# Eight-core hybrid encoder step: front, solve, unit order and buffers redone, up stage in pairs of units

### What does this kernel compute?

```python
xn   = rmsnorm(x, norm1_g)
proj = xn @ w_in                    # [b_a | c_a | x_a | q k v | z | beta | alpha | gate_a | gate_b]
y_a  = (b_a * causal_conv(c_a * x_a, w=3)) @ w_a_out
q, k, v = split(silu(causal_conv(qkv, w=4)));  q, k = l2norm(q) * HEAD_K ** -0.5, l2norm(k)
g, beta = -exp(a_log) * softplus(alpha + dt_bias), sigmoid(beta)
# gated delta rule in chunks, per head
A   = strict_lower(k @ k.T * exp(gc_i - gc_j) * beta)
sol = solve(I + A, [v * beta, k * beta * exp(gc)])           # unit lower triangular
U   = w_v - w_k @ S;  o = q_g @ S + P @ U;  S = S * exp(g_last) + k_t.T @ U
y_b = (rmsnorm(o, onorm_g) * silu(z)) @ w_b_out
h   = x + (sigmoid(gate_a) * y_a + sigmoid(gate_b) * y_b) @ w_o
y   = h + square(relu(rmsnorm(h, norm2_g) @ w_up)) @ w_down
out = rmsnorm(y, final_g)           # with the last conv rows and the states S
```

### Which lines change?

- Front: x and the first k/v weights arrive in cuts; three products of zeros run on TensorE ahead of the data. The squares of x and their sum move from GpSimd to ScalarE and VectorE. The projection onto beta and alpha (gates), which followed as a block of its own, is multiplied inside the loop over the arriving x slices.
- k/v stage: the remainders of the k/v weights and the core's own normalised rows move from GpSimd to VectorE; two convolution accumulators for one; other order of steps.
- Solve: ScalarE packs the diagonal blocks and GpSimd masks them in the ticks, so one transpose stands for four; e1 and e2 multiply 32x32 blocks in place of masked 128x128 ones, e3 loses its transposes, the masked block matrices that GpSimd and VectorE wrote go; ScalarE and VectorE place the blocks.
- Units: other numbers of units between the steps; weight remainders 5 ahead in 6 buffers (3 ahead in 5), fewer of them on GpSimd; w_o results are read straight from PSUM.
- Up stage: results of two units are read, squared and split as one; 8 PSUM banks in turn for 4; four units for two begin together. The squares of h are folded by halves on GpSimd in three spread steps, and one product sums them where eight did.
- End: all but the last squares are summed on GpSimd; 20 spare products on TensorE; the output leaves in two parts by two queues.

```diff
-OP_AFTER = (19, 21)
+OP_AFTER = (20, 22)
+N_WARM = 3
...
-FIRST_TICK = 14
-OWN_AT = 12
+FIRST_TICK = 15
+OWN_AT = 20
 CONVO_AT = 0
-REST_AT = 0
+REST_AT = 1
+EARLY_REST = 4
...
-FILL = (2, 2, 2, 1, 1, 1, 1, 1, 1, 1, 1)
-SOLVE_END = 1
+CUMULATED_AT = 6
+FILL = (2, 2, 2, 2, 2, 1, 1, 1, 1, 1, 1)
+SOLVE_UNITS = (2, 2, 2, 2, 2, 2, 2, 2, 1, 0)
+SOLVE_END = 2
+ROOTS_AT = 8
...
-EARLY = {"wo": (2, 6), "up": (2, 6)}
-NSPLIT, AHEAD = 5, 3
-SPLIT_AFTER = (41, 42, 43)
+EARLY = {"wo": (2, 6), "up": (4, 5)}
+NSPLIT, AHEAD = 6, 5
+NA = 5
...
+FIRST_BANKS = (0, 1, 2, 3, 7, 4)
+TURN_BANK = 6
+SSQ_BANK, ROW_BANKS, ROW_REST = 5, (5, 6), (7, 384)
...
+FOLD_AT = (8, 14, 20)
+OUT_PARTS = ((0, 5), (5, KD))
+N_SPARE = (12, 8)
...
+UP_BANKS = (0, 1, 4, 5, 6, 7, 2, 3)
+UP_PAIRS = TF // 2
...
-        merging = n < N_MIX + KD + AHEAD
-        e = lo_pool if n % (2 if merging else 3) == 0 else lo_dve
+        at_row, at_up = N_MIX + NSPLIT <= n < N_MIX + KD + AHEAD, N_MIX + KD + AHEAD <= n < N_MIX + KD + TF
+        e = lo_pool if at_row and n % 3 == 0 or at_up and n % 6 == 0 else lo_dve
...
+        if n not in (1, 2):
+            steps.append(("kv", n))
         if n == 3:
-            steps += [("gates1", 0), ("rows", 0), ("conv", 0)]
+            steps += [("hi", 2), ("rest", 2), ("gates1", 0), ("turn", 0), ("gates", 0), ("gates", 1), ("gates", 2)]
+        if n == 4:
+            steps += [("rows", 0), ("gates", 3)]
+        if n == 5:
+            steps += [("conva", 0), ("conv", 0), ("hi", 3), ("late", 0), ("rest", 3), ("convo", 0), ("conva", 1)]
...
+            def gate_products(g, k):
+                a, b = GROUPS[g]
+                for n, x in enumerate((x_hi, x_lo)):
+                    done = mm(ps[:, BA_BANK[g], 0:b - a], w8c[:, k, :], x[:, k, a:b], start=(k == 0 and n == 0),
+                              stop=(k == KD - 1 and n == 1))
+                return done
+            def gates_of(k):
+                for g in range(3):
+                    done = gate_products(g, k)
+                    if k == KD - 1:
+                        done.then_inc(ba_done, 1)
+            def front_products():
+                pe.wait_ge(set_up, 2)
+                for n in range(N_WARM):
+                    done = mm(ps[:, 7, :], w8c[:, n, :].bitcast(F32), w8c[:, 0:4, :].bitcast(F32), start=True, stop=True)
+                done.then_inc(warmed, 1)
+                for k in range(KD):
+                    if k == 0:
+                        pe.wait_ge(kvw_lo_done, 1)
+                        pe.wait_ge(x_lo_done, 1)
+                        kv_products(0, 0, 0, kv_bank(0))
+                        pe.wait_ge(x_lo_done, 2)
+                        for g in (1, 2):
+                            kv_products(0, g, 0, kv_bank(g))
+                        continue
+                    if k == 2:
+                        pe.wait_ge(kvw_lo_done, 2)
+                    pe.wait_ge(x_lo_done, k + 2)
+                    if k == KD - 1:
+                        gates_of(k - 1)
...
+                    for a, b in PAIRS:
+                        done = mm(ps[b:b + QP, 2, h * QP:(h + 1) * QP], an[a:a + QP, c, h, b:b + QP],
+                                  inv_t[a:a + QP, H * c + h, :], start=True, stop=True)
...
+                for h in range(H):
+                    done = mm(ps[QP:2 * QP, 3, (H + h) * QP:(H + h + 1) * QP], in1[0:QP, c % 2, h, :],
+                              inv[0:QP, H * c + h, :], start=True, stop=True)
...
-                    nc.tensor.transpose(ps[0:n, 6, h * n:(h + 1) * n], tt[0:n, c % 4, h, 0:n], ident[0:n, 0:n])
-                for h in range(H):
-                    done = mm(ps[0:n, 6, (H + h) * n:(H + h + 1) * n], an[n:P, c, h, 0:n], tt[n:P, c % 4, h, n:P],
+                    done = mm(ps[0:n, 6, h * n:(h + 1) * n], an[n:P, c, h, 0:n], tt[n:P, c % 4, h, n:P],
...
+                    pe.wait_ge(h_folded, 3)
+                    pe.wait_ge(*released[max(m for m in range(job_of["dn", 0]) if bank_of(m) == 4)])
+                    mm(ps[:, 4, 0:OWN], ones, hsq[:, 0, :], start=True, stop=True).then_inc(mlp_ssq, 1)
...
+                spare(N_SPARE[0])
+                last_sums()
+                spare(N_SPARE[1])
...
+                    for h in range(H):
+                        done = fn(ksq[0:n, h, :], ps[0:n, 4, h * P:(h + 1) * P], ACT.Square,
+                                  accum_out=gate["kss"][0:n, c, h:h + 1])
...
-                        nc.scalar.copy(lo_t[:, m % 2, :], ps[:, bank, OWN:2 * OWN]).then_inc(part_act, 1)
+                        nc.scalar.copy(lo_t[:, :, :], ps[:, bank - 1:bank + 1, OWN:2 * OWN]).then_inc(part_act, 1)
...
+                def add_square(k):
+                    dve.wait_ge(sq_done, k + 1)
+                    if k > 1:
+                        dve.wait_ge(sums_d, k - 1)
+                    tensor(sum_d[:, :], squares[:, 0, :] if k == 1 else sum_d[:, :], squares[:, k, :], ALU.add).then_inc(sums_d, 1)
...
+            def kv_rest(f):
+                dve.wait_ge(kv_done, 3 * (f - 1))
+                split_kv(f, 0, D, f + 2)
+            def own():
+                here = slice(OWN0 - HALO, NX)
+                tensor(xn[:, :, :], x_hi[:, :, here].bitcast(F32), x_lo[:, :, here].bitcast(F32), ALU.add).then_inc(xn_sum, 1)
+                dve.wait_ge(xn_sum, 1)
+                dve.wait_ge(rbc_done, 2)
+                tensor(xn[:, :, :], xn[:, :, :], rbc[:, None, here].to_broadcast([P, KD, NOWN]), ALU.mult).then_inc(xn_done, 1)
...
+                    solve_step(nc.vector.transpose(inv_rows[:, :, :].rearrange("p i c -> p c i"),
+                                                   packed[:, :, :].rearrange("p s c -> p c s")))
...
-                tensor(tt[:, c % 4, :, :], heads(3, P, P), dxt[:, c % 2, :, :], ALU.add).then_inc(t1_done, 1)
+                if c == 0:
+                    dve.wait_ge(tt_zero, 1)
+                for a, b in PAIRS:
+                    done = nc.vector.tensor_copy(tt[b:b + QP, c % 4, :, a:a + QP],
+                                                 ps[b:b + QP, 3, 0:H * QP].rearrange("p (h c) -> p h c", h=H))
...
-                    tensor(wo_t[:, m, :], ps[:, bank, 0:OWN], lo_t[:, m, :], ALU.add).then_inc(dve_read, 1)
-                    dve.wait_ge(*released[job])
-                    both(hh[:, i, :], wo_t[:, m, :], 0.5, x_res[:, i, :], ALU.mult, ALU.add).then_inc(h_done, 1)
+                    both(wo_t[:, m, :], ps[:, bank, OWN:2 * OWN], 0.5, x_res[:, i, :], ALU.mult, ALU.add).then_inc(x_added, 1)
+                    dve.wait_ge(x_added, i + 1)
+                    both(hh[:, i, :], ps[:, bank, 0:OWN], 0.5, wo_t[:, m, :], ALU.mult, ALU.add).then_inc(h_done, 1)
...
+                    tensor(up_s[:, :, :], ps[:, bank - 1:bank + 1, 0:OWN], lo_t[:, :, :], ALU.add).then_inc(up_read, 1)
                     dve.wait_ge(*released[job])
-                    if i >= 3:
-                        dve.wait_ge(hid_lo, i - 2)
-                    both(hid[:, i % 3, :], up_s[:, m, :], 0.0, up_s[:, m, :], ALU.max, ALU.mult).then_inc(sq_hid, 1)
+                    if pair > 1:
+                        dve.wait_ge(hid_lo, pair - 1)
+                    both(hid[:, pair % 2, :, :], up_s[:, :, :], 0.0, up_s[:, :, :], ALU.max, ALU.mult).then_inc(sq_hid, 1)
...
-                for k in range(4):
-                    pool.wait_ge(x_in[k], 16)
-                    tensor(squares[:, k, :], x_raw[:, k, :], x_raw[:, k, :], ALU.mult).then_inc(sums_p, 1)
-                    n_sums += 1
-                    if k:
-                        pool.wait_ge(sums_p, n_sums)
-                        tensor(sum_p[:, :], squares[:, 0, :] if k == 1 else sum_p[:, :], squares[:, k, :], ALU.add).then_inc(sums_p, 1)
-                        n_sums += 1
...
-                tensor(kvw_lo[:, f % 2, :], kvw[:, f % 2, :], kvw_hi[:, f % 2, :].bitcast(F32), ALU.subtract
-                       ).then_inc(kvw_lo_done, 1)
...
+                    if i in FOLD_AT:
+                        fold = FOLD_AT.index(i)
+                        half = 4 >> fold
+                        pool.wait_ge(*((h_folded, fold) if fold else (hsq_done, KD)))
+                        tensor(hsq[:, 0:half, :], hsq[:, 0:half, :], hsq[:, half:2 * half, :], ALU.add).then_inc(h_folded, 1)
+                    for pair in delayed(i // 2, UP_PAIRS) if i % 2 else ():
+                        pool.wait_ge(hid_hi, pair + 1)
+                        f = slice(2 * pair, 2 * pair + 2)
+                        tensor(hidc[:, f, 1, :], hid[:, pair % 2, :, :], hidc[:, f, 0, :].bitcast(F32), ALU.subtract).then_inc(hid_lo, 1)
```

More of the change, by code:

```diff
@@ L58 @@
 COL_GB = COL_GA + D
-C_ID, C_ONE, C_LOW, C_UP, C_BLK_LOW, C_BLK_UP, C_OFF = (n * P for n in range(7))
-C_END = 7 * P
+C_ID, C_ONE, C_LOW, C_UP, C_UNDER = (n * P for n in range(5))
+C_END = 4 * P + QP
 V_G1, V_G2, V_FG = 0, KD, 2 * KD
@@ L194, in plan @@
             tick += 1
+        if g == 2 and 1 < f < EARLY_REST:
+            steps += [("hi", f + 2), ("rest", f + 2)]
         if g == 2 and f:
```

(106 more changed lines are left out.)

510 lines of the change are left out of this document (275 added, 235 removed).

### Where does the old version spend its time?

How to read it: one execution, slowest core, us unless ns; L and a number is a source line. 1 busy time by engine, 2 the same in 40 slices (tenths; PEclk the granted TensorE clock), 3 DMA queues, 4 the chain that set the end, 5 groups by cost and what they waited for, 6 DMA issues and landing times.

```text
span 500.4 us, 10217 instructions; the slowest of 8 cores (496.0 to 500.4 us)
## 1 busy us (share of the span) xinstructions
PE 443.5 (89%) x3385; PEld 426.9 (85%) x3385; DVE 343.4 (69%) x579; ACT 193.6 (39%) x356; POOL 227.1 (45%) x231
## 2 busy tenths in 40 slices
PE   0579999599999999899999998996799999999993
PEld 0579899599999999799999877996799899999992
DVE  1991478879997888865555456668787778557662
ACT  3720322133533233113131222244666666655640
POOL 3951222615461255198562003137587776433430
PEclk9998999979999999999999999989899999999997
DMA  7910111011030787443121265627677777767641
GB/s 201 310 44 0 44 44 43 0 44 43 1 126 7 208 277 255 162 169 128 43 86 43 86 217 169 208 89 212 196 230 250 245 246 225 256 216 247 223 158 47
DMA packets 21775, 72.52 MB, mean 145 GB/s; under 512 B 2904, under 2 KB 4060, under 8 KB 21724
## 3 DMA queue, kind: packets, MB, share of 16 engines
q1 hardware_dynamic: 21724, 71.87, 44.4%
HBM read 70.69 MB, written 1.17 MB: 144 GB/s over the span
## 4 chain that ended last, share of the span: by engine, by line
PE 49%; DVE 22%; issue 8%; DMA 7%; POOL 6%; ACT 5%; SPq 2%; DVEq 1%; ACTq 0%; POOLq 0%
PE ps L616 12%; PE ps L927 7%; PE ps L907 6%; DMA w_ring<-w_units 4%; DMA kv_raw<-w_kv 3%; POOL w_lo L1739 3%; DVE acc L1324 3%; POOL hidden L1775 3%; PE ps L928 3%; DVE inv_rows L1378 2%; DVE inv_part L1376 2%; DVE hidden_sq L1563 2%; ACT w_hi L1121 2%; PE ps L901 2%; PE ps L647 2%
## 5 line engine op out<-in xcount | busy, mean ns | idle before, releaser
L616 PE MATMUL ps<-x_hi,kv_hi 128*128 128x348 f32 (+1 forms) x192 | 64.7, 337 | 20.7 <-DVE kv_lo L1223 15.2
L1739 POOL TENSOR_TENSOR w_lo<-w_ring,w_hi 128x1024 fp32r<-128x1024 f32 x24 | 57.9, 2413 | 48.6 <-ACT w_hi L1121 47.6
L1121 ACT CAST w_hi<-w_ring 128x1024 fp32r<-128x1024 f32 x68 | 70.9, 1048 | 14.7 <-DMA w_ring<-w_units 10.0
L1482 DVE TENSOR_TENSOR w_lo<-w_ring,w_hi 128x1024 fp32r<-128x1024 f32 x44 | 59.2, 1354 | 19.9 <-ACT w_hi L1121 19.8
L927 PE MATMUL ps<-h_scaled,w_hi 128*128 128x288 f32 x256 | 65.5, 343 | 6.0 <-DVE h_scaled L1491 4.0
L907 PE MATMUL ps<-xn,w_ring 128*128 128x144 f32 (+1 forms) x512 | 67.3, 289 | 1.6 <-DVE o_pt L1449 1.2
L927 PE MATMUL ps<-hidden,w_hi 128*128 128x288 f32 x256 | 64.7, 342 | 3.1 <-POOL w_lo L1739 1.7
L907 PEld LDWEIGHTS ps<-xn,w_ring 128*128 128x128 f32 x512 | 64.5, 190 | 2.5 <-issue 2.3
L616 PE MATMUL ps<-x_lo,kv_hi 128*128 128x348 f32 (+1 forms) x192 | 62.9, 328 | 0.0
L616 PE MATMUL ps<-x_hi,kv_lo 128*128 128x348 f32 (+1 forms) x192 | 62.9, 328 | 0.0
L928 PE MATMUL ps<-hidden,w_lo 128*128 128x144 f32 x256 | 57.8, 231 | 0.0
(11 more groups left out here) (269 smaller groups left out, 868.6 us busy)
## 6 DMA issues: line engine op xcount, KB each, us to landing
w_ring<-w_units SPq DMA_DIRECT2D x108, 512.0 KB, 4.6
x_raw<-x_t SPq DMA_DIRECT2D x8, 520.0 KB, 10.3
kv_raw<-w_kv SPq DMA_DIRECT2D x8, 512.0 KB, 3.8
w_over_a<-w_units SPq DMA_DIRECT2D x4, 512.0 KB, 7.1
kv_raw<-w_units SPq DMA_DIRECT2D x2, 512.0 KB, 3.8
x_res<-x_t SPq DMA_DIRECT2D x1, 576.0 KB, 7.3
y_t<-y_sb SPq DMA_DIRECT2D x2, 288.0 KB, 2.3
w_over_hi<-w_units SPq DMA_DIRECT2D x1, 512.0 KB, 4.5
```

Of the source, the lines that this page charges most:

```text
L616: done = mm(ps[:, bank, 0:b - a], y[:, s, w], x[:, k, a:b], start=(k == 0 and n == 0), stop=(k == KD - 1 and n == 2))
L1121: nc.scalar.copy(sw_hi[m % NSPLIT][:, :], slot_of(n)).then_inc(hi_act, 1)
L1482: tensor(sw_lo[m][:, :], slot_of(n), sw_hi[m][:, :].bitcast(F32), ALU.subtract).then_inc(lo_dve, 1)
L1739: tensor(sw_lo[m][:, :], slot_of(n), sw_hi[m][:, :].bitcast(F32), ALU.subtract).then_inc(lo_pool, 1)
```

### How fast was the old version?

| what | value |
|---|---|
| time, median of 2 runs | 503.88 us (503.17 to 504.59) |
| profiled execution: its time, its span on the slowest core | 501.95 us, 500.4 us |
| TensorE busy, instructions | 443.5 us (89%), 3385 |
| VectorE, ScalarE, GpSimd busy | 343.4, 193.6, 227.1 us |
| TensorE busy in 0 to 12.5 us, 12.5 to 25 us and 25 to 37.5 us | 0.00, 7.21 and 9.59 us |
| TensorE busy in 487 to 500.4 us (13.4 us) | 5.15 us |
| TensorE's longest wait in 56 to 215 us: for half_onorm, the last write of the gate arithmetic | 5.7 us |
| GpSimd, w_lo of 128x1024 (24 of 68) against VectorE (44 of 68), mean of one | 2413 ns, 1354 ns |
| VectorE inv_rows, the four block transposes before the solve | 8.04 us of the chain, from 169.29 us |
| TensorE e1 (L731) and e2 (L739) in 212 to 310 us | 8.5 and 8.4 us |
| memory read | 70.69 MB, 144 GB/s over the span; 236 and 233 GB/s in 425 to 450 and 450 to 475 us |

### Faster or slower?

Run time went down by 8.7%.

The kernel after takes 459.77 us (median of 11 runs, 457.6 to 462.17). Against the kernel before the ratio is 0.913, with a 95% interval of 0.9096 to 0.9164: 44 us less, from 503.88 us. Some executions had one die at a lower clock; they are left out of every comparison here.

A forecast was written before the change was run, and what follows sets the result against it. The prediction took TensorE to bound nearly every stage (443.5 of 500.4 us busy). Its terms, 15 + 4 + 5 + 9 + 1.7 + 1.3 = 36 us, gave 468 us, range 456 to 482.

The forecast's parts named there:

- e2: Group of products in the solve's triangular inverse, 8.4 us of TensorE work; smaller blocks were to help save about 5 us.
- Front and k/v stage: Start of the kernel: 15 us from quicker x_lo and gate products moved into waits, 4 us from earlier gate arithmetic.
- x_lo would fall to about 1.4 us: Front, VectorE: with GpSimd's sums gone, each x_lo was expected near 1.4 us, from 2.6 us.
- the discount on the k/v stage: k/v stage: most of a 5.7 us wait should go, but VectorE takes over kv_lo and own rows, leaving 4 us.
- The gate products under the x loop: Front: gate products, 6.83 and 2.74 us alone on the chain, move into TensorE's waits; part of the 15 us.
- Solve and recurrence: Triangular solve under units on TensorE: smaller blocks and no transposes should save about 5 us.
- Last stages: w_o and w_up: deeper weight buffers, paired reads and eight banks return 9 us; eight sums becoming one, 1.7 us.
- room for 16 in w_o and w_up: w_o and start of w_up at w_down's rate: room for 98 more products, 12 us; with the rest of w_up about 16.
- The end: End of the kernel: a gain of 1 to 2 us, entered in the sum as 1.3 us.
- The way to 505 us: k/v stage and w_up: VectorE, busy 343.4 us and given more, becomes the limit, eating later gains: about 505 us.

### Why was the prediction right, and where it was short?

The prediction was 468 us, within 456 to 482; measured were 459.77 us. The direction and the mechanism held, and the gain was undersized: 36 us forecast and 44 measured.

The main cause of the outcome: wide work was taken off GpSimd while VectorE works. With four squares of x and their three sums put back on GpSimd alone the kernel took 471.2 us, 9 us more by its ratio to the kernel before (0.931 against 0.913), and with GpSimd's old share of the weight remainders of the last stages alone 468.6 us, 9 to 10 us more. k/v remainders and own rows on GpSimd are worth about 6 more, by difference of runs. That is some 25 of the 44 us. Three things carry it. A VectorE instruction with two inputs in SBUF was held up beside one of GpSimd that reads SBUF: 64 columns took 1.94 us in place of 0.22 and ended 0.09 us after GpSimd's. TensorE, which got x more slowly, stayed longer at a granted clock of 1.2 GHz, to 25.1 us in place of 17.0, an estimated 4 of the 9 us that the squares cost. And GpSimd itself needs 2559 ns for a remainder that VectorE does in 1311. In the last stages the shares of the first and the third were not separated.

Point by point:

- Front and k/v stage: 15 + 4 us forecast, 23.1 measured. That x_lo would fall to about 1.4 us was right (1.30). The step that failed is the discount on the k/v stage, "but VectorE takes over kv_lo and the own rows". The takeover brought time and did not cost it: the 24 convolution taps on VectorE take 1388 ns each with it (1590 before), and 1692 when the k/v remainders and own rows are back on GpSimd with the squares, against 1391 with the squares alone. VectorE took on 20 more remainders of w, six of k/v, four more adds (not the seven that the prediction has, as it did three before) and the own rows, and its busy time fell from 343.4 to 313.3 us; only some 12 of these 30 us are the block transposes that were dropped and the sums of squares of k that ScalarE does now. With the squares, the k/v remainders and the own rows on GpSimd and the gate products behind the x loop, the last k/v product started at 153.75 us, not 135.95, and the kernel took 479.5 us. The prediction had no term for the clock.
- The gate products under the x loop (6.83 and 2.74 us on the chain before) were counted in the 15 us. As a block behind the loop they make the last k/v product start only 3.0 us later (463.7 us in all). The x_lo gain and the filled waits were in part the same time: only 3.1 of the block's 7.62 us had fitted into waits.
- Solve and recurrence: 5 us forecast, 4.2 measured. The triangular inverse did shrink on TensorE, by 9.1 us (31.0 to 21.9), and about half came back as time. TensorE's idle time there stayed the same (7.0 and 7.1 us); other products took more, the unit products on xn 67.2 us for 65.0 and products of the chunk matrices 2.4 for 0.7. That the forecast is near the measured figure is in part luck. This part was read from the two traces and not isolated.
- Last stages: 9 + 1.7 us forecast, 15.85 measured (6.55 + 7.8 + 1.5). The prediction saw room for 16 in w_o and w_up and took 9; 14.35 of it came back. The term was mis-sized because it priced buffers, paired reads and banks, and left out GpSimd's share. That share alone, put back, took w_up from 65.9 to 72.85 us, which is 6.95 of its 7.8. w_o's 6.55 us hardly depend on share, depth and banks (1.8 us back with all three undone). Up to the first w_up product TensorE of the kernel before waits for mixed_split, h_scaled and two weight remainders, and its granted clock is 0.92 on six of eight cores, against 1.00 after, where none of these waits shows:

```profile
PE ps L927 <- DVE mixed_split L1487: 2.0, 1, 2.0
PE ps L927 <- DVE h_scaled L1491: 1.2, 1, 1.2
PE ps L927 <- DVE w_lo L1482: 0.9, 1, 0.9
PE ps L927 <- POOL w_lo L1739: 0.8, 1, 0.8
```

The other 4.0 us of waits for h_scaled fall at the start of w_up (0.4 after). Whether the results read straight from PSUM or another part of the change removed them stays open. Paired reads in w_up were not run alone either.
- The end: 1.3 forecast, 0.9 measured, with 20 spare products and two output queues.
- The way to 505 us, a VectorE that becomes the limit, did not occur: in 335 to 360 us, one of its fullest stretches, VectorE is busy 23.22 of 25 us, and TensorE still 24.68.

The sum was off by 8 us in one direction. As far as the runs show, both large misses have one root: work on GpSimd was left out of the price, though it slowed VectorE, and with it TensorE. VectorE's busy time before the change was taken as work, when a part of it was waiting for another engine.

### What carries over to other kernels?

If an engine's instruction of one shape has different durations in different stretches, look at what runs beside it before counting its busy time as load. Moving wide two-input work from GpSimd to an already busier VectorE can lower the load of both: with twelve wide instructions moved back to GpSimd (and the squares of x with them) VectorE was busy 320.6 us and GpSimd 156.9, against 313.3 and 109.6 with the twelve on VectorE. Here it paid where TensorE waited for VectorE's result. A wait taken away at the start can also bring the full clock earlier, so look at the granted clock beside the waits. And two fixes for the same wait do not add: after the first, price the second anew.

### What did the runs show of the hardware?

- Products of zeros on TensorE ahead of the data (4.58 us of them, from 2.21 us) bought little. On the slowest core TensorE sat idle for 2.80 us behind them, and the first 15 k/v products took 0.28 us each. The kernel before, where none ran ahead, began at the same pace. On four of the eight cores the first three k/v products did follow each other at 0.16 to 0.24 us, with a granted clock of 1.00. Then TensorE waited for x_lo, and the next products came at 0.29 us each (on one of the four after six more fast ones and another wait).
- 32x32 blocks in f32: the 128 instructions of e1, which alternate between two places of the array, are busy 3.7 us in all (0.029 us each); the 64 of e2's second part, all in one place, also 3.7 us (0.058 each). The Trainium skill, "TensorE: Matmul & The Clock Gate", section "Wait — 56ns, not 53.3ns?", has a floor of about 25 ns from start to start however small the product. In e2's second part the starts recorded on the slowest core lie 31 ns apart or more, above it; inside most groups of sixteen of e1 they lie 7 and 25 ns apart by turns, so half of them lie under it, and there the measurement decides.
- On the chip that ran four of the kernels with parts put back the granted clock also fell under full load, to 0.81 in single stretches, when TensorE had been busy without a pause. With the share of GpSimd, depth and banks of the last stages as before, one core has it from 149.6 to 164.7 us and from 169.7 to 184.8. Windows of that core, PE busy 15.00 of 15 us:

```profile
145.00:160.00 15.00, 15.00 (x109) 15.00 (x109) 11.14 (x29) 7.33 (x26) 5.57 (x15) 0.87 0.44 147
160.00:175.00 15.00, 15.00 (x108) 14.85 (x107) 12.08 (x29) 5.11 (x20) 8.10 (x21) 0.88 0.81 247
```

The kernel before took 505.8 us on that chip, so ratios on one chip were compared and not times.
